# A hybrid diffusion trunk in split-precision matmuls: some low parts of weights made by GpSimd, boundary slabs issued apart, merged chunks split earlier

## The chip, the cores and the metric

The kernel runs on one core of one Trainium2 chip. The metric is device time in microseconds of one execution. Of the kernel before there are three timed runs: 1484.71 us (median), 1484.25 and 1486.94; the profiled execution took 1486.11 us. The engines are called PE (TensorE), DVE (VectorE), ACT (ScalarE), POOL (GpSimd) and SP (SyncE).

## The reference, cut to what matters

Two layers over 384 tokens (256 latent, 128 context), model width 1024, feed-forward width 2816, all float32. Each layer:

```python
mod = silu(cond) @ w_mod + b_mod                      # sh1, sc1, g1, sh2, sc2, g2
h = rmsnorm(x, g_mix) * (1 + sc1) + sh1
q, k, v, u, gb, gc, pv, gates = project(h @ w_in)     # gates: sigmoid, 4 x 1024
br = stack([attention_a, short_conv, attention_c, pool_mix])
proj = einsum('btkc,kcd->btkd', br, w_br)
x = x + g1 * (sum(gates * proj, axis=2) @ w_o)
h2 = rmsnorm(x, g_ffn) * (1 + sc2) + sh2
a, b = split(h2 @ w_gu, 2)
x = x + g2 * ((silu(a) * b) @ w_down)
```

## The kernel before

**Units and slabs.** Activations are kept transposed: 128 channels of a chunk on the partitions, 384 tokens along the free axis. The weights of a layer are cut into 176 units, in the order of work: 0 to 27 projections, 28 to 91 gates and branch projections, 92 to 99 output projection (N_O = 92), 100 to 143 feed-forward a and b (N_F = 100), 144 to 175 down (N_D = 144). A unit makes 128 output channels and contracts over K chunks of 128 (K is 8; 4 for branch projections; 6, 6, 5, 5 in down). Two units share a slab of weights, loaded by SP into `raw`, a ring of four slabs.

**Split precision.** Each float32 operand is a high part and a low part in the fast float32 format, and each product is three matmuls (`product`, L757 to L761). Of a unit's weights, ACT makes the high part (`split` of ACT, L1067, the copy at L1074) and DVE the low part, raw minus high (`split` of DVE, L1311, at L1316). Both go into rings of four units, `w_hi` and `w_lo`, three units ahead of PE (LOOKAHEAD = 3). ACT waits for PE to be done with unit n - 4, DVE waits for the high part, PE waits for the low part (`lo_ready`), and SP waits for the low part of a slab's last unit before it loads over that slab.

**Order.** Every engine runs its own list in order. For each unit n, ACT's `slot` does split(n + 3), then the hooks of n, then `post` (what reads the bank of n); DVE's `slot` (L1593) does split(n + 3), the hooks, and the steps before and after the split. Output units and down units evict first. Hooks are laid out by `plan` (L128). Those that matter here, all only in layer 0, for the modulation of layer 1:

- `load_next` (ACT, L1157): waits until DVE is through with a piece (`dot_both`), then issues the load of the piece after next into `mod_t`. `dot_next` (DVE, L1413): two products of 1024 elements with a running sum (L1422). They sit in every second unit from 105 on, down to unit 171.
- `load_tail_next` (ACT, L1164): three loads of 1 MB, two DMAs each, into `tail_h0`, `tail_h1` and `tail_w`. All three are hooks of unit N_D + 4 = 148. PE uses them after unit 175.

**Norms.** Ahead of units 0 and 100 stands a norm: PE sums squares, POOL takes the power (`rms`), PE broadcasts it; then, chunk by chunk, DVE makes `nx` (L1560) and `nf` (L1565), ACT `h_hi` (L1229), DVE `h_lo` (L1321). PE works off units n, n + 1, n + 2 together, a chunk of `h` at a time (`three_units`, L795), after it has waited for all three low parts of weights. The high and low part of the fourth unit (3 or 103) are made in the slot of the first, so behind the norm on ACT and DVE.

**Merging.** The gated branch projections are added up in `merged`: DVE multiplies, POOL adds (`merge`, L1745). After the last of four branches, behind a loop of two passes over units 60 to 75, ACT and DVE split the eight chunks of `merged` into `br_hi` and `br_lo` (L1278, L1670), and the output units use them chunk by chunk.

**POOL** has the window sums of the pool branch (L1728, L1734, L1742), the merges (L1753), the sums of squares (`add_square`, L1711), a few small powers, and is idle for the rest.

Of the kernel before, what the change touches and what calls it, by code (L numbers as in the profile page):

```python
# [35 lines left out]
DC = D // P  # L36
# [91 lines left out]
def plan():  # L128
# [97 lines left out]
    for x, at in enumerate((2, 4, 6, 8, 10, 12)):  # L226
        hooks[AC + at - 2].insert(0, ("load", x))
        hooks[AC + at].append(("mod", x))
        hooks[AC + at + 1].insert(0, ("sel", x))

# [17 lines left out]
    hooks[base["down"] + 4] += [("load_tail_next", x) for x in range(3)]  # L248
# [11 lines left out]
assert U % RING == 0 and S % RING == 0  # L260

# [36 lines left out]
def program(nc, io, sizes):  # L298
    with ExitStack() as ctx:
# [189 lines left out]
        lo_ready = signal("lo_ready", U, before=8)  # L489
# [123 lines left out]

        def run_hooks(engine, l, n, it, hook, takes, mid):
# [35 lines left out]
        def _(sp):  # L650
            def slab(l, s, it=0, per=0):
# [5 lines left out]
                sp.wait_ge(*lo_ready(l, LAST_UNIT[before] - wrap + it * (2 * per)))  # L657
# [93 lines left out]
        def _(pe):  # L751
# [43 lines left out]
            def three_units(l, n, chunk_ready, chunks=range(DC)):  # L795

                if chunks[0] == 0:
                    for m in range(n, n + 3):
                        pe.wait_ge(*lo_ready(l, m))
# [45 lines left out]
            def hook(l, what, i, it):  # L845
# [85 lines left out]
                elif what == "pool":  # L931
# [3 lines left out]
                    pe.wait_ge(*lo_ready(l, n + 4))  # L935
# [48 lines left out]
            with pe.Fori(0, DEPTH) as l:  # L984
# [14 lines left out]
                with pe.Fori(0, 2) as it:  # L999
# [66 lines left out]
        def _(act):  # L1066
# [58 lines left out]

            def square(l, k):
# [9 lines left out]
            def hook(l, what, i, it):  # L1136
# [27 lines left out]
                elif what == "load_tail_next":  # L1164
# [3 lines left out]
                             tail_in[i].sem)  # L1168
                elif what == "kout":
# [63 lines left out]
            def slot(l, n, it=0, per=0):  # L1233
# [4 lines left out]
                else:  # L1238
# [28 lines left out]
            for n in range(LOOKAHEAD):  # L1267
                split(0, n)
# [3 lines left out]
            with act.Fori(0, DEPTH) as l:  # L1272
                for n in range(0, N_AC):
                    slot(l, n)
                with act.Fori(0, 2) as it:
                    for n in range(N_AC, N_AC + 16):
                        slot(l, n, it, 16)
                for d in range(DC):  # L1278
                    act.wait_ge(*merge_done(l, 16 + d))
                    act.mul(br_hi[:, d, :], merged[:, d, :], 0.5).then_inc(merged_hi.sem, 1)  # L1280
# [27 lines left out]
        def _(dve):  # L1308
            chain = Steps(dve_step, sizes, "dve")

            def split(l, n, it=0, per=0):  # L1311

                dve.wait_ge(*hi_ready(l, n + it * per))
# [84 lines left out]

            def mod_columns(c, src, t, b, summed, done):
# [7 lines left out]
            def hook(l, what, i, it):  # L1407
# [5 lines left out]
                elif what == "dot_next":  # L1413
# [12 lines left out]
                    if i % 2:  # L1426
# [4 lines left out]
                            .then_inc(dot_ready.sem, 1)  # L1431
                elif what == "stat":
# [228 lines left out]
            with dve.Fori(0, DEPTH) as l:  # L1661
# [3 lines left out]
                with dve.Fori(0, 2) as it:  # L1665
                    chain.enter("branches", it)
                    for n in range(N_AC, N_AC + 16):
                        slot(l, n, it, 16)
                    chain.leave(2)
                for d in range(DC):  # L1670
                    dve.wait_ge(*merged_hi(l, d))
                    lo_part(br_lo[:, d, :], merged[:, d, :], br_hi[:, d, :], 0.5).then_inc(merged_split.sem, 1)
# [35 lines left out]
        def _(pool):  # L1708
# [49 lines left out]

            pool.wait_ge(*chain.made(pool.memset(exponent[:, :], -0.5)))
            for k in range(DC):  # L1760
                add_square(0, k - 8)
            rms(0, 0)
            pool.wait_ge(*loaded_all(0, 0))
            with pool.Fori(0, DEPTH) as l:
# [68 lines left out]
```

## Time and profile before

| | |
|---|---|
| runs | 1484.71 us median (1484.25 to 1486.94) |
| profiled execution | 1486.11 us, span 1484.4 us |
| PE | 1438.8 us busy, 97% of the span |
| DVE | 870.6 us, 59% |
| ACT | 589.2 us, 40% |
| POOL | 177.6 us, 12% |
| mean granted clock of TensorE | 0.990 |

The times in the rows below count from the start of the span. In the timeline a row that stands for several instructions has their number behind an x; the time in front of the engine is how long they took, and square brackets say how long the engine had been idle and who ended that. PE's matmuls overlap: one of 384 columns is begun every 0.17 us, though each is shown with 0.33 us.

### The profile page before, as it was taken

What the parts mean: (1) busy time and instruction counts of PE and PEld (TensorE: products, weight loads), DVE (VectorE), ACT (ScalarE), POOL (GpSimd) and SP (SyncE); (2) the same over time, 40 slices, a digit from 0 to 9 for tenths busy, and PEclk for the clock granted to TensorE, in tenths of its full rate; (3) what the DMA queues carried; (4) which work ended last, traced back from release to release, by engine and by line L of the source; (5) the groups of instructions that cost most, each with busy time, mean ns of one, the idle gap of its engine ahead of it and who ended that gap; (6) DMA issues with size and microseconds to landing.
All of it is one profiled execution on the core that took longest, in us unless ns stands there. A gap on an engine that the chain in (4) does not pass through costs nothing.

```text
span 1484.4 us, 26130 instructions
## 1 busy us (share of the span) xinstructions
PE 1438.8 (97%) x9053; PEld 1378.3 (93%) x9053; DVE 870.6 (59%) x1609; ACT 589.2 (40%) x1082; POOL 177.6 (12%) x173
## 2 busy tenths in 40 slices
PE   5999999999999999998998999999999999999998
PEld 4899999998988999998988999999999989999998
DVE  3776666543444877776776866665453674455433
ACT  3544454532333433332244454544332453333322
POOL 2220020111222000000012201101131300000000
PEclk7999999999999999999999999999999999999999
DMA  9732123256766555547663322242344724332341
GB/s 312 217 121 86 57 86 114 86 180 204 222 217 198 185 184 178 190 152 244 212 189 107 115 86 67 80 132 91 104 130 139 255 86 142 125 129 90 114 131 50
DMA packets 208909, 215.58 MB, mean 145 GB/s; under 512 B 7897, under 2 KB 202777, under 8 KB 208665
## 3 DMA queue, kind: packets, MB, share of 16 engines
q1 hardware_dynamic: 178616, 168.50, 36.1%
q10 hardware_dynamic: 29760, 44.57, 9.1%
q8 instruction: 62, 1.02, 0.3%
q0 software_dynamic: 416, 1.05, 0.2%
q14 instruction: 55, 0.44, 0.1%
HBM read 211.98 MB, written 2.11 MB: 144 GB/s over the span
## 4 chain that ended last, share of the span: by engine, by line
PE 76%; DVE 8%; issue 7%; ACT 3%; ACTq 2%; DMA 2%; DVEq 0%; POOL 0%; POOLq 0%
PE bank L759 23%; PE bank L760 22%; PE bank L761 22%; DVE unread L1422 4%; ACT w_hi L1074 3%; PE tr L928 2%; PE sc L904 2%; PE tr L913 2%; DVE w_lo L1316 2%; PE sc L830 1%; PE tr L860 1%; DVE ff_f L1348 1%; ACTq L629 1%; DMA mod_t<-in_w_mod_t 1%; ACTq L636 1%
## 5 line engine op out<-in xcount | busy, mean ns | idle before, releaser
L759 PE MATMUL bank<-h_hi,w_lo 128*128 128x384 f32 x1664 | 568.3, 342 | 10.9 <-DVE h_lo L1321 6.9
L761 PE MATMUL bank<-h_hi,w_hi 128*128 128x384 f32 x1664 | 558.4, 336 | 0.0
L760 PE MATMUL bank<-h_lo,w_hi 128*128 128x384 f32 x1664 | 558.1, 335 | 0.0
L1316 DVE TENSOR_TENSOR w_lo<-raw,w_hi 128x1024 fp32r<-128x1024 f32 (+3 forms) x352 | 385.0, 1097 | 294.1 <-ACT w_hi L1074 293.9
L1074 ACT CAST w_hi<-raw 128x1024 fp32r<-128x1024 f32 (+3 forms) x352 | 322.4, 922 | 130.6 <-PE bank L761 108.3
L759 PEld LDWEIGHTS bank<-h_hi,w_lo 128*128 128x128 f32 x1664 | 313.8, 189 | 23.2 <-issue 12.5
L760 PEld LDWEIGHTS bank<-h_lo,w_hi 128*128 128x128 f32 x1664 | 314.0, 189 | 0.0
L761 PEld LDWEIGHTS bank<-h_hi,w_hi 128*128 128x128 f32 x1664 | 313.7, 189 | 0.0
L759 PE MATMUL bank<-br_hi,w_lo 128*128 128x384 f32 (+1 forms) x384 | 131.9, 343 | 3.3 <-DVE br_lo L1322 3.3
L761 PE MATMUL bank<-br_hi,w_hi 128*128 128x384 f32 (+1 forms) x384 | 128.6, 335 | 0.0
L760 PE MATMUL bank<-br_lo,w_hi 128*128 128x384 f32 (+1 forms) x384 | 128.4, 334 | 0.0
L759 PE MATMUL bank<-f_hi,w_lo 128*128 128x384 f32 x352 | 119.2, 339 | 8.6 <-DVE w_lo L1316 8.6
L760 PE MATMUL bank<-f_lo,w_hi 128*128 128x384 f32 x352 | 118.4, 336 | 0.0
L761 PE MATMUL bank<-f_hi,w_hi 128*128 128x384 f32 x352 | 118.4, 336 | 0.0
L1753 POOL TENSOR_TENSOR merged<-merged,gate_t 128x384 f32<-128x384 f32 x48 | 69.5, 1458 | 386.4 <-DVE gate_t L1364 386.4
L1189 ACT ACTIVATE prob<-sc,st,q_rs 128x384 f32<-128x384 f32 (+1 forms) x96 | 56.6, 596 | 100.3 <-DVE st L1499 50.2
L1422 DVE SCALAR_TENSOR_TENSOR unread<-mod_t,cond_all 128x1024 bf16<-128x1024 f32 x68 | 83.0, 1221 | 2.6 <-DMA mod_t<-in_w_mod_t 1.4
L759 PEld LDWEIGHTS bank<-br_hi,w_lo 128*128 128x128 f32 x384 | 72.1, 188 | 8.6 <-issue 4.7
L1086 ACT ACTIVATE f_hi<-ff_f 128x384 f32 (+1 forms) x44 | 23.1, 525 | 136.4 <-DVE ff_f L1348 136.4
L759 PEld LDWEIGHTS bank<-f_hi,w_lo 128*128 128x128 f32 x352 | 66.7, 190 | 10.3 <-DVE w_lo L1316 10.2
L760 PEld LDWEIGHTS bank<-br_lo,w_hi 128*128 128x128 f32 x384 | 72.2, 188 | 0.0
L761 PEld LDWEIGHTS bank<-br_hi,w_hi 128*128 128x128 f32 x384 | 72.1, 188 | 0.0
(191 smaller groups left out, 1292.0 us busy)
## 6 DMA issues: line engine op xcount, KB each, us to landing
raw<-in_w_in SPq DMA_DIRECT2D x120, 512.0 KB, 4.6
raw<-in_w_gate_up SPq DMA_DIRECT2D x88, 512.0 KB, 4.4
raw<-in_w_down SPq DMA_DIRECT2D x48, 384.0 KB, 3.7
mod_t<-in_w_mod_t ACTq DMA_DIRECT2D x34, 512.0 KB, 3.4
raw<-in_w_branch SPq DMA_DIRECT2D x64, 256.0 KB, 3.7
mod_w<-in_w_mod ACTq DMA_DIRECT2D x32, 512.0 KB, 4.9
raw<-in_w_out SPq DMA_DIRECT2D x16, 512.0 KB, 4.5
start_w<-in_w_mod SPq DMA_DIRECT2D x12, 512.0 KB, 8.7
```

The lines of the kernel that those rows point to most:

```text
L759: pe.matmul(out, w[1], r[0], start=start, stop=False)
L760: pe.matmul(out, w[0], r[1], start=False, stop=False)
L761: return pe.matmul(out, w[0], r[0], start=False, stop=stop)
L904: ins = pe.matmul(sc[:, g, nk * n:nk * n + nk], q_[a, 4 * m + c, P * t:P * t + P], k_[a, ks], start=r == 0, stop=r == 2)
L913: ins = pe.transpose(tr[:, g, P * b:P * b + P], prob[:, i % 2, g, P * b:P * b + P], ident)
L928: ins = pe.matmul(tr[64 * g:64 * g + 64, 0, to], vals[:, m, v, 64 * g:64 * g + 64], prob_t[:, i % 2, g, b + n, :], start=b == 0, stop=v == ...
L1074: act.copy(to, src).then_inc(hi_ready.sem, 1)
L1086: act.mul(f_hi[:, c, :].rearrange("p a t -> p (a t)"), ff_f[:, i % 2, :], 0.5).then_inc(ff_hi.sem, 1)
L1189: ins = act.activation(prob[:, i % 2, g, nk * n:nk * n + nk], sc[:, g, nk * n:nk * n + nk], ACT.Exp, scale=q_rs[:, 2 + 4 * m + c, r:r + 1] ...
L1316: dve.tensor_tensor(to, src, hi.bitcast(F32), ALU.subtract).then_inc(lo_ready.sem, 1)
L1422: dve.scalar_tensor_tensor(unread[:, :], mod_t[:, i % 2, :], 1.0, cond_all[:, c, :], ALU.mult, ALU.mult, accum_out=dot_sums[:, i % 2, c:c ...
L1753: pool.tensor_tensor(m, m, gate_t[:, d % 4, :], ALU.add).then_inc(merge_done.sem, 1)
```

## The change

Five things change.

1. POOL makes the low part of 21 units of each layer in place of DVE: 3, 99, every fourth from 103 to 143 and every fourth from 147 to 175 (all have n % 4 = 3). It waits for the high part and for DVE's low part of the unit before. PE and SP wait on a signal of their own for them (`pool_lo`). PE gets explicit waits for bank readers that were implied by DVE's order.
2. ACT makes the high part of unit 3 and of unit 103 ahead of the norm, not in the slot behind it.
3. The three `load_tail_next` move from unit 148 to units 150, 156 and 162.
4. Chunks 0 to 3 of `merged` are split in the slots of units 84 to 87, in the second pass; chunks 4 to 7 stay behind it.
5. The loop of two passes is written out on PE, ACT and DVE.

```diff
+    for d in range(4):
+        hooks[AC + 8 + d].append(("merged", d))
...
-    hooks[base["down"] + 4] += [("load_tail_next", x) for x in range(3)]
+    for x in range(3):
+        hooks[base["down"] + 6 + 6 * x].append(("load_tail_next", x))
...
+POOL_UNITS = [3, N_F - 1] + list(range(N_F + 3, N_D, 4)) + list(range(N_D + 3, U, 4))
...
@@ SP, slab
-                sp.wait_ge(*lo_ready(l, LAST_UNIT[before] - wrap + it * (2 * per)))
+                n = LAST_UNIT[before]
+                if n in POOL_AT:
+                    sp.wait_ge(*pool_done(l, n - wrap, it, 2 * per))
+                else:
+                    sp.wait_ge(*low_done(l, n - wrap, it, 2 * per))
...
@@ PE, unit
-                pe.wait_ge(*lo_ready(l, n + it * per))
+                if n in POOL_UNITS:
+                    pe.wait_ge(*pool_done(l, n, it, per))
+                    if n == N_F + 3:
+                        pe.wait_ge(*late_ready(l, 3))
+                    elif u["kind"] == "b":
+                        pe.wait_ge(*ff_prod(l, u["i"] - 2 + it * 4))
+                else:
+                    pe.wait_ge(*low_done(l, n, it, per))
...
@@ ACT
+            def merged_chunk(l, d):
+                act.wait_ge(*merge_done(l, 16 + d))
+                act.mul(br_hi[:, d, :], merged[:, d, :], 0.5).then_inc(merged_hi.sem, 1)
...
-                else:
+                elif n not in (0, N_F):
                     split(l, n + LOOKAHEAD, it, per)
...
+                split(l, N_F + 3)
                 norm(l, 1)
...
+                    split(l + 1, 3)
                     norm(l + 1, 0)
...
@@ DVE, split
+                if n in POOL_UNITS:
+                    return
...
@@ POOL
+            def low(l, n, it=0):
+                pool.wait_ge(*hi_ready(l, n + it * 8))
+                pool.wait_ge(*low_done(l, n - 1, it, 8))
+                to, src = weights_of(n, w_lo)
+                hi, _ = weights_of(n, w_hi)
+                pool.tensor_tensor(to, src, hi.bitcast(F32), ALU.subtract).then_inc(pool_lo.sem, 1)
...
                 for k in range(8):
+                    if k == 3:
+                        low(l, N_F - 1)
                     add_square(l, k)
                 rms(l, 1)
-                for k in range(8, 16):
+                low(l, N_F + 3)
+                with pool.Fori(0, 4) as it:
+                    for n in (N_F + 7, N_F + 11):
+                        low(l, n, it)
+                for n in (N_F + 39, N_F + 43):
+                    low(l, n)
+                for k in range(8, 16, 2):
+                    low(l, N_D + 4 * (k - 8) + 3)
+                    low(l, N_D + 4 * (k - 8) + 7)
                     add_square(l, k)
+                    add_square(l, k + 1)
                 with pool.If(l < DEPTH - 1):
                     rms(l + 1, 0)
+                    low(l + 1, 3)
```

At the start, `low(0, 3)` follows `rms(0, 0)` on POOL, and ACT splits units 0 to 3 ahead of the first norm.

## Rows read from the trace of the kernel before

**Rows 1.** Waits of PE: engine, line, waited for: us, times, longest us

```profile
PE bank L759 <- DVE w_lo L1316: 12.2, 6, 5.4
```

**Rows 2.** Timeline of PE: start, us, engine, line; idle time before, releaser

```profile
439.27 0.45 PE L759 MATMUL bank<-br_hi,w_lo 128*128 128x384 f32 x1 [1.66 <-DVE br_lo L1322]
...
480.89 0.44 PE L759 MATMUL bank<-h_hi,w_lo 128*128 128x384 f32 x1 [1.01 <-DVE h_lo L1321]
...
792.96 0.44 PE L759 MATMUL bank<-h_hi,w_lo 128*128 128x384 f32 x1 [3.62 <-DVE w_lo L1316]
```

**Rows 3.** Stretches: length, then PE, PEld, DVE, ACT, POOL busy, PEclk, DMA, GB/s

```profile
691.50:699.00 7.50, 5.13 (x18) 5.08 (x18) 4.92 (x9) 2.62 (x4) 0.00 (x0) 0.55 1.08 363
787.00:798.00 11.00, 7.38 (x34) 7.06 (x33) 5.48 (x11) 5.78 (x9) 0.21 (x1) 0.84 0.45 130
```

**Rows 4.** Timeline: high parts, first matmuls of units 107 and 143, layer 0

```profile
501.10 1.04 ACT L1074 CAST w_hi<-raw 128x1024 fp32r<-128x1024 f32 x1
...
510.20 0.33 PE L759 MATMUL bank<-h_hi,w_lo 128*128 128x384 f32 x1
...
657.35 1.03 ACT L1074 CAST w_hi<-raw 128x1024 fp32r<-128x1024 f32 x1
...
659.96 0.33 PE L759 MATMUL bank<-h_hi,w_lo 128*128 128x384 f32 x1
```

**Rows 5.** Timeline: the same for unit 143 of layer 1

```profile
1369.22 1.04 ACT L1074 CAST w_hi<-raw 128x1024 fp32r<-128x1024 f32 x1
...
1380.39 0.33 PE L759 MATMUL bank<-h_hi,w_lo 128*128 128x384 f32 x1
```

**Rows 6.** Line L1742 (ns min/median/max), and the timeline at 151 us

```profile
L1742 POOL TENSOR_TENSOR ps_b<-ps_b,const x16: 195/202/1184, 153.0 to 941.7; 128x8 f32<-128x8 f32 x16
...
151.03 1.15 DVE L1514 TENSOR_SCALAR prob<-prob,st 128x384 f32<-128x384 f32 x1
...
151.06 0.91 POOL L1728 TENSOR_TENSOR ps_a<-pin 128x431 f32<-128x431 f32 x1 [6.03 <-DVE pin L1529]
```

**Rows 7.** Timeline at 312 us, a merge of POOL beside DVE

```profile
312.46 1.00 POOL L1753 TENSOR_TENSOR merged<-merged,gate_t 128x384 f32<-128x384 f32 x1 [19.28 <-DVE gate_t L1364]
...
312.75 1.80 DVE L1316 TENSOR_TENSOR w_lo<-raw,w_hi 128x1024 fp32r<-128x1024 f32 x1 [0.44 <-ACT w_hi L1074]
```

**Rows 8.** Timeline of DVE: low part of unit 94, layer 0

```profile
436.65 1.29 DVE L1316 TENSOR_TENSOR w_lo<-raw,w_hi 128x1024 fp32r<-128x1024 f32 x1 [0.20 <-ACT w_hi L1074]
```

**Rows 9.** Timeline: first h_hi and h_lo ahead of the feed-forward, layer 0

```profile
479.19 0.99 ACT L1229 ACTIVATE h_hi<-nx,modc,gain 128x256 fp32r<-128x256 f32 x2
...
480.28 0.56 DVE L1321 TENSOR_TENSOR h_lo<-nf,h_hi 128x384 fp32r<-128x384 f32 x1 [0.59 <-ACT h_hi L1229]
```

**Rows 10.** Timeline of DVE at the start: low parts of units 0 to 2, first nf

```profile
24.07 3.48 DVE L1316 TENSOR_TENSOR w_lo<-raw,w_hi 128x1024 fp32r<-128x1024 f32 x3
...
28.25 0.67 DVE L1565 TENSOR_SCALAR nf<-nx,gain,modc 128x256 f32<-128x256 f32 x2
```

**Rows 11.** Timeline: first h_hi and nf of layer 1

```profile
773.64 0.98 ACT L1229 ACTIVATE h_hi<-nx,modc,gain 128x256 fp32r<-128x256 f32 x2 [1.00 <-DVE nx L1560]
...
773.64 0.67 DVE L1565 TENSOR_SCALAR nf<-nx,gain,modc 128x256 f32<-128x256 f32 x2
```

**Rows 12.** Timeline of DVE: low parts of units 131 and 132, layer 0

```profile
589.96 1.23 DVE L1316 TENSOR_TENSOR w_lo<-raw,w_hi 128x1024 fp32r<-128x1024 f32 x1 [0.25 <-ACT w_hi L1074]
...
591.57 1.22 DVE L1316 TENSOR_TENSOR w_lo<-raw,w_hi 128x1024 fp32r<-128x1024 f32 x1
```

**Rows 13.** Timeline of DVE: low parts of units 147 and 148, layer 0

```profile
673.70 1.69 DVE L1316 TENSOR_TENSOR w_lo<-raw,w_hi 128x768 fp32r<-128x768 f32 x2 [0.16 <-ACT w_hi L1074]
```

**Rows 14.** Timeline of ACT around the tail loads, layer 0

```profile
684.12 2.10 ACTq L636 DMA_DIRECT2D tail_h<-in_w_mod  x4
686.39 5.41 ACTq L636 DMA_DIRECT2D tail_w<-in_w_mod  x2
691.99 0.83 ACT L1074 CAST w_hi<-raw 128x768 fp32r<-128x768 f32 x1 [7.40 <-issue]
```

More of the change, by code:

```diff
@@ L260 @@
 assert U % RING == 0 and S % RING == 0
+POOL_UNITS = [3, N_F - 1] + list(range(N_F + 3, N_D, 4)) + list(range(N_D + 3, U, 4))
+POOL_AT = {n: k for k, n in enumerate(POOL_UNITS)}
+NPL = len(POOL_UNITS)
+LO_AT = [n - sum(m <= n for m in POOL_UNITS) for n in range(U)]
 class Signal:
@@ L487, in program @@
         cond_tanh = signal("cond_tanh", 0)
-        lo_ready = signal("lo_ready", U, before=8)
+        lo_ready = signal("lo_ready", U - NPL, before=8)
+        pool_lo = signal("pool_lo", NPL, before=2)
         vec_ready = signal("vec_ready", 1)
@@ L612, in program, with low_done, pool_done @@
         cond_row = nc.dram_tensor("cond_row", (2, D), F32, kind="Internal").ap()
+        def low_done(l, n, it=0, per=0):
+            step = per - (2 if per == 8 else 0)
+            return lo_ready(l, (LO_AT[n] if n >= 0 else LO_AT[n + U] - (U - NPL)) + it * step)
+        def pool_done(l, n, it=0, per=0):
+            return pool_lo(l, (POOL_AT[n] if n >= 0 else POOL_AT[n + U] - NPL) + (it * 2 if per else 0))
         def run_hooks(engine, l, n, it, hook, takes, mid):
@@ L798, in three_units @@
                     for m in range(n, n + 3):
-                        pe.wait_ge(*lo_ready(l, m))
+                        pe.wait_ge(*low_done(l, m))
                 for k in chunks:
@@ L934, in hook @@
                     n = BASE["pv"] + 8 * (i // 2) + i % 2 + 1
-                    pe.wait_ge(*lo_ready(l, n + 4))
+                    pe.wait_ge(*low_done(l, n + 4))
                     for to, at in ((LAT, 16), (CTX, 32 + T_LAT)):
@@ L998, in _ @@
                     after(l, n)
-                with pe.Fori(0, 2) as it:
+                for it in range(2):
                     for n in range(N_AC, N_AC + 16):
@@ L1168, in hook @@
                              tail_in[i].sem)
+                elif what == "merged":
+                    if it:
+                        merged_chunk(l, i)
                 elif what == "kout":
@@ L1266, in _ @@
             start(0)
-            for n in range(LOOKAHEAD):
+            for n in range(LOOKAHEAD + 1):
                 split(0, n)
@@ L1274, in _ @@
                     slot(l, n)
-                with act.Fori(0, 2) as it:
+                for it in range(2):
                     for n in range(N_AC, N_AC + 16):
                         slot(l, n, it, 16)
-                for d in range(DC):
-                    act.wait_ge(*merge_done(l, 16 + d))
-                    act.mul(br_hi[:, d, :], merged[:, d, :], 0.5).then_inc(merged_hi.sem, 1)
+                for d in range(4, DC):
+                    merged_chunk(l, d)
                 for n in range(N_O, N_F):
@@ L1397, in after_split, with merged_chunk @@
                         .then_inc(conv_ready.sem, 1)
+            def merged_chunk(l, d):
+                dve.wait_ge(*merged_hi(l, d))
+                lo_part(br_lo[:, d, :], merged[:, d, :], br_hi[:, d, :], 0.5).then_inc(merged_split.sem, 1)
             def mod_columns(c, src, t, b, summed, done):
@@ L1431, in hook @@
                             .then_inc(dot_ready.sem, 1)
+                elif what == "merged":
+                    if it:
+                        merged_chunk(l, i)
                 elif what == "stat":
@@ L1664, in _ @@
                     slot(l, n)
-                with dve.Fori(0, 2) as it:
-                    chain.enter("branches", it)
+                for it in range(2):
                     for n in range(N_AC, N_AC + 16):
                         slot(l, n, it, 16)
[L1669 to L1672, printed above, removed]
+                for d in range(4, DC):
+                    merged_chunk(l, d)
                 for n in range(N_O, N_F):
@@ L1762, in _ @@
             rms(0, 0)
+            low(0, 3)
             pool.wait_ge(*loaded_all(0, 0))
```

1 line of the change is left out of this document (added).

## Prediction

> **What bounds the kernel now.** I read the page first: TensorE (PE) is busy 97% of the span, so only its idle stretches can give time back. The view of waits says who ends them: 12.2 us in six waits end with a low part of weights made by VectorE (DVE) [rows 1]. Five of them lie in the down stage of layer 0, the longest (5.4 us) before unit 152; the sixth, 3.62 us, is before unit 3 of layer 1 [rows 2], which leaves 12.2 - 5.4 - 3.6 = 3.2 us for the four short ones. The timeline of PE also has 1.66 us before the output projection and 1.01 us before the feed-forward [rows 2], both much the same in layer 1. Last come the stretches around the two long waits: the granted clock is 0.55 and 0.84 of full there [rows 3], part of them at the lower level (1.2 GHz). That costs 7.5 x 0.45 = 3.4 us, less half of the 2.4 us in which PE was idle, so 2.2 us, and 11.0 x 0.16 = 1.8 us.
>
> What feeds PE is a chain ScalarE (ACT, high part) then DVE (low part). In the feed-forward of layer 0, DVE also works on the next layer's modulation (L1422), ACT waits for that before it issues the next load, and the chain is slower than PE. The high part of unit 107 is ready at 502.14 and PE wants it at 510.20, 8.06 us of slack; for unit 143 it is 658.38 and 659.96, 1.58 us [rows 4]. Nine groups of four units take the chain (657.35 - 501.10)/9 = 17.36 us each and PE (659.96 - 510.20)/9 = 16.64. In layer 1 there is no such work and unit 143 has 1380.39 - 1370.26 = 10.1 us [rows 5]. So the change must be judged in layer 0's feed-forward and down stage and at the three norms, where PE waits for DVE directly.
>
> **Two facts that price a GpSimd (POOL) low part.** First its length, which no row shows. POOL's product of 8 elements takes 0.20 us at the median, a merge of 384 elements 1.00 us [rows 6, 7]: (1.00 - 0.20)/376 = 2.13 ns an element, so 1024 elements take 1.00 + 640 x 2.13 = 2.36 us, 768 take 1.82, 640 take 1.55. The window sum of 431 elements took 0.91 [rows 6], which by the same working gives 1.89 us for 1024: lower end. In proportion to 384 elements it is 2.68: upper end. I take 2.36, as the merge has, like the low part, two different tensors as inputs. The Trainium skill (GPSIMD Engine Reference, section 3.1) has 4497 ns for a two-input add of 2048 elements; that would be an estimate of some 2.3 us for 1024 and would lower the sum below by about 1 us.
>
> Second, POOL and DVE shut each other out. A merge ran 312.46 to 313.46; the DVE low part issued at 312.75 took 1.80 us instead of 1.22, ending 1.09 us after the merge [rows 7]. A one-input multiply of DVE, issued 0.03 us before a window sum of POOL, took 1.15 us and ended after it [rows 6]. So a DVE operation with two SBUF inputs, or such a one-input form, stands still until POOL is through: DVE does not win 1.22 us for each unit given away, it can lose more. The Trainium skill speaks against this part of the change (GPSIMD Engine Reference, section 4.1: two-input elementwise work belongs on VectorE, GpSimd being about two times slower). By that factor alone, with no blocking, the sum would be that of rival 1; what makes the difference is in the rows on blocking.
>
> **The change part by part.**
>
> Merged chunks 0 to 3 early. PE now waits to 439.27 for chunk 0 [rows 2]. With it ready, the next limit is the low part of unit 94, done at 436.65 + 1.29 = 437.94 [rows 8], since three_units asks for all three low parts first. Gain 439.27 - 438.00 = 1.27 us a layer, at most 1.66: **-2.55 us** in two layers. The eight operations lie in gate slots of 16.64/4 = 4.2 us and take about half a us each; covered. Unrolling the loops removes register work and branches off the path: 0, with no row for the cost of more code to fetch.
>
> Feed-forward norms. ACT starts h_hi at 479.19, without a pause behind its copy of the fourth late row [rows 9]. The high part of unit 103 now takes that place: 479.19 to 480.24. POOL then holds the port 480.27 to 482.63, just when h_lo, issued at 480.28, is what PE waits for [rows 9]. It ends at 482.63 + 0.42 instead of 480.84: +2.2 us, twice: **+4.4 us** (2 x 1.75 to 2 x 2.5). In this norm DVE makes a chunk in about the time that PE takes for one, so nothing is won back. Without blocking ACT's 0.95 us each remain. DVE no longer splits unit 103 after the norm; PE does not wait there now, so 0.
>
> Start. POOL's low part of unit 3 waits for that of unit 2, which ends at 24.07 + 3.48 = 27.55 [rows 10], and holds the port to 29.95, while the first nf is issued at 28.25: **+1.6 us** (1.15 to 1.9). The path through the modulation rows starts from there, so it is passed on.
>
> Between the layers. ACT is idle for 1.00 us before h_hi at 773.64 [rows 11]; the split of unit 3 fits there. POOL runs 773.62 to 775.98 and holds nf, issued at 773.64 [rows 11]: **+2.2 us** (1.75 to 2.5). In return unit 3 is ready early: PE's wait of 3.62 us goes, which came from ACT and DVE restarting their layer loop, and with its 0.17 of pipeline that is 3.8, and the 1.8 of low clock [rows 2, 3]: **-5.6 us**.
>
> Feed-forward and down of layer 0. In a group DVE makes the low part of unit 131 at 589.96 and that of 132 at 591.57, ending 592.79 [rows 12]. After: POOL 589.96 to 592.32, unit 132 ends 1.09 later, 593.41: the chain gets **longer** by 0.62 us a group, 5.6 in nine. Slack at unit 143 would be 1.58 - 5.6 = -4.0, and POOL needs 2.4 behind the high part, so PE waits for 6.4 us by unit 143, from about unit 123 on (slack falls by 6.48/9 = 0.72 a group now, by 1.34 then: 8.06 - 4 x 1.34 = 2.7 at unit 123). In the down stage the same working gives for 768 elements: before, two low parts take 1.69 from 673.70, to 675.39 [rows 13]; after, 673.70 + 1.82 + 0.68 = 676.20, +0.8, and about +1.0 where an add of squares sits ahead on POOL's queue, +0.65 for 640 elements. Over the seven intervals from 143 to 171: 0.62 + 0.8 + 3 x 0.65 + 2 x 1.0 = 5.4. The tail loads held ACT from 684.12 to 691.80, so the high part of unit 152 came 7.5 late at 691.99 [rows 14]. Set apart, each pair costs ACT 1.05 (four issues in 2.10 [rows 14]), 0.9 of it on the chain, once under POOL's time: +2.3. Sum for the high part of unit 171: 5.6 + 5.4 - 7.5 + 2.3 = +5.8, and POOL's later end behind it +0.9: **+6.7 us** (0.2 with the short POOL time, 12.3 with the long one). PE has no slack of its own here, so the low clock behind the 5.4 us wait is inside the chain's time already. Layer 1: 10 us of slack, 0.
>
> Low clock. Waits of 1.66 us leave the clock up, 3.62 brought it down [rows 2, 3]. The wait before each feed-forward becomes 1.01 + 2.2 = 3.2, between them, nearer the second: I count one of the two, **+1.7 us** (0 to 3.4).
>
> **How the numbers follow.** Against the profiled execution (1486.11 us, span 1484.40): -2.55 + 4.4 + 1.6 + 2.2 - 5.6 + 6.7 + 1.7 = +8.45, 1494.6 us. The median of the runs lies 1.40 lower, so **1493.2 us**. All short ends together give -3.3 + 3.5 + 1.15 + 1.75 - 5.6 + 0.2 = -2.3, or 1482.4; all long ends -2.1 + 5.0 + 1.9 + 2.5 - 5.6 + 12.3 + 3.4 = +17.4, or 1502.1.
>
> **Rivals.** (1) *POOL does not shut out DVE for this form*, or so finely that both go on. Then DVE's chain gets shorter by 0.28 a group (unit 132 could start at 591.29), slack at 143 is 4.1, above 2.4, and no wait arises; the down stage loses its 8.6 us of waits and 2.2 of low clock and keeps perhaps 1.5; norms +1.9, merged -2.55, between the layers -5.6: -15.6, or **1469.1 us**. Against it: rows 6 and 7. It decides as soon as a low part of DVE beside POOL keeps 1.22 us. (2) *POOL is short* (under 1.9 us): the loss in feed-forward vanishes, **1482.4 us**. (3) *The tail loads cost the same apart*: the last pair took 5.41 us for two issues [rows 14]; if that is the queue and not the bunching, 7.5 us come back, **1501 us**. It is the case in which that part doesn't do what it says.
>
> Chances: forecast with its long end 0.56, (1) 0.24, (2) 0.14, (3) 0.06. The range 1467 to 1501 leaves out the long ends and little else. A measurement of this kernel can tell about 0.2% (3 us) from no change. Faster by more: (1) and some of (2), 0.33; within: 0.10; slower: 0.57.
>
> **What would show it.** Right: POOL low parts of 2.3 to 2.4 us; DVE low parts beside them of 2.2 us instead of 1.22; PE waits on POOL from about unit 123 of layer 0 on, none in layer 1's loop; before each feed-forward a wait of 3.2 us instead of 1.01; the waits of 3.62 and 5.4 us gone. Wrong: DVE undisturbed beside POOL, or slack of unit 143 at 3 us or more. The prediction fails most if one of these two holds, since blocking carries most of the 16.6 us of losses.

## The result and the profile after

The changed kernel took **1499.59 us** (median of four runs, 1496.58 to 1501.69) against 1484.62 for the kernel before: ratio 1.0102, interval 1.0089 to 1.0116. It is 1.0% slower. The profiled execution took 1497.83 us with a span of 1496.1, 11.7 us longer than before.

The page's first part, the busy times (us, share of the span, instructions), shows the trade that was made:

```profile
PE 1442.5 (96%) x9053; PEld 1380.7 (92%) x9053; DVE 855.3 (57%) x1567; ACT 589.6 (39%) x1082; POOL 266.3 (18%) x215
```

POOL works 88.7 us more, DVE only 15.3 us less, though 42 low parts went over, which at 1.22 us and less would be some 45 us. DVE's remaining operations got longer. The same is in the costliest groups; the mean of DVE's low parts is now 1155 ns, and it was 1095 ns with none on POOL (the first experiment below):

```profile
L1357 DVE TENSOR_TENSOR w_lo<-raw,w_hi 128x1024 fp32r<-128x1024 f32 (+3 forms) x310 | 357.6, 1155 | 295.8 <-ACT w_hi L1104 295.6
L1811 POOL TENSOR_TENSOR w_lo<-raw,w_hi 128x1024 fp32r<-128x1024 f32 (+2 forms) x42 | 90.3, 2149 | 424.5 <-ACT w_hi L1104 418.1 <-DVE w_lo L1357 6.3
```

The waits of PE (releaser: us, times, longest), which answer to [rows 1]: the 12.2 us of waits on DVE's low parts are down to 1.5, and 13.5 us on POOL's low parts stand in their place.

```profile
PE bank L782 <- DVE h_lo L1362: 15.1, 5, 4.6
PE bank L782 <- POOL w_lo L1811: 13.5, 12, 1.9
...
PE bank L782 <- DVE w_lo L1357: 1.5, 2, 1.0
```

**The norm ahead of the feed-forward** (timeline, layer 0), which answers to [rows 2, 9]. POOL starts 0.83 us ahead of `h_lo`, `h_lo` takes 1.93 instead of 0.56 and ends 0.4 behind POOL. PE's wait is 3.33 instead of 1.01, and its first matmul takes 0.69 instead of 0.44: the clock falls to its lower level (granted 0.59 over the 4 us from 483.5, where it was 1.00 from 480 to 485 before).

```profile
481.38 2.34 POOL L1811 TENSOR_TENSOR w_lo<-raw,w_hi 128x1024 fp32r<-128x1024 f32 x1 [3.14 <-ACT w_hi L1104]
482.21 1.93 DVE L1362 TENSOR_TENSOR h_lo<-nf,h_hi 128x384 fp32r<-128x384 f32 x1 [1.54 <-ACT h_hi L1267]
...
484.20 0.69 PE L782 MATMUL bank<-h_hi,w_lo 128*128 128x384 f32 x1 [3.33 <-DVE h_lo L1362]
```

**A group of the feed-forward** (timeline, layer 0), which answers to [rows 12]. One DVE low part is gone, and the next takes 2.30 instead of 1.22, for it stands still until POOL is through at 600.50.

```profile
598.12 2.38 POOL L1811 TENSOR_TENSOR w_lo<-raw,w_hi 128x1024 fp32r<-128x1024 f32 x1 [15.60 <-ACT w_hi L1104]
...
599.28 2.30 DVE L1357 TENSOR_TENSOR w_lo<-raw,w_hi 128x1024 fp32r<-128x1024 f32 x1 [0.38 <-ACT w_hi L1104]
```

**The chain over the whole feed-forward**, which answers to [rows 4]: the high parts of units 107 and 143, then PE's first wait on POOL, before unit 123, and one of the down stage, before unit 147.

```profile
505.96 1.03 ACT L1104 CAST w_hi<-raw 128x1024 fp32r<-128x1024 f32 x1
...
668.60 1.04 ACT L1104 CAST w_hi<-raw 128x1024 fp32r<-128x1024 f32 x1
```
```profile
582.72 0.43 PE L782 MATMUL bank<-h_hi,w_lo 128*128 128x384 f32 x1 [0.98 <-POOL w_lo L1811]
...
687.72 0.44 PE L782 MATMUL bank<-f_hi,w_lo 128*128 128x384 f32 x1 [1.60 <-POOL w_lo L1811]
```

(668.60 - 505.96)/9 = 18.07 us a group; before it was 17.36.

**Between the layers**, which answers to [rows 2, 11]: POOL holds `nf` for two microseconds, the first matmul comes after a wait of 3.72 us instead of 1.74 and at the lower level (granted 0.50 from 788.9 to 793, before 1.00 from 775 to 780), and the wait before unit 3 is 0.84 instead of 3.62, now of PE's own ("issue").

```profile
785.22 2.69 DVE L1614 TENSOR_SCALAR nf<-nx,gain,modc 128x256 f32<-128x256 f32 x2
...
788.90 0.69 PE L782 MATMUL bank<-h_hi,w_lo 128*128 128x384 f32 x1 [3.72 <-DVE h_lo L1362]
...
805.23 0.43 PE L782 MATMUL bank<-h_hi,w_lo 128*128 128x384 f32 x1 [0.84 <-issue]
```

### The profile page after: what moved, and what is told of

Read it like the earlier page. It is cut to its first block, busy times and chain, and to the rows that moved or that the text cites. A ratio compares the mean times of both kernels' runs of the same rounds, so it can differ in the third digit from the quotient of the medians.

```text
span 1496.1 us, 26081 instructions
## 1 busy us (share of the span) xinstructions
PE 1442.5 (96%) x9053; PEld 1380.7 (92%) x9053; DVE 855.3 (57%) x1567; ACT 589.6 (39%) x1082; POOL 266.3 (18%) x215
## 4 chain that ended last, share of the span: by engine, by line
PE 78%; issue 7%; DVE 7%; ACT 4%; DMA 1%; ACTq 1%; POOL 1%; DVEq 0%; POOLq 0%
PE bank L782 24%; PE bank L784 22%; PE bank L783 22%; DVE unread L1468 4%; ACT w_hi L1104 3%; PE tr L958 2%; PE sc L934 2%; PE tr L943 2%; PE sc L860 1%; DVE w_lo L1357 1%; PE tr L890 1%; POOL w_lo L1811 1%; DVE ff_f L1389 1%; ACTq L648 1%; DMA mod_w<-in_w_mod 1%
## 5 line engine op out<-in xcount | busy, mean ns | idle before, releaser
L1357 DVE TENSOR_TENSOR w_lo<-raw,w_hi 128x1024 fp32r<-128x1024 f32 (+3 forms) x310 | 357.6, 1155 | 295.8 <-ACT w_hi L1104 295.6
L1811 POOL TENSOR_TENSOR w_lo<-raw,w_hi 128x1024 fp32r<-128x1024 f32 (+2 forms) x42 | 90.3, 2149 | 424.5 <-ACT w_hi L1104 418.1
L782 PE MATMUL bank<-br_hi,w_lo 128*128 128x384 f32 x384 | 131.9, 343 | 1.5 <-DVE w_lo L1357 1.5
L784 PE MATMUL bank<-br_hi,w_hi 128*128 128x384 f32 x384 | 128.6, 335 | 0.0
L783 PE MATMUL bank<-br_lo,w_hi 128*128 128x384 f32 x384 | 128.4, 334 | 0.0
```

Of the source, the lines that this page charges most:

```text
L782: pe.matmul(out, w[1], r[0], start=start, stop=False)
L783: pe.matmul(out, w[0], r[1], start=False, stop=False)
L784: return pe.matmul(out, w[0], r[0], start=False, stop=stop)
L1357: dve.tensor_tensor(to, src, hi.bitcast(F32), ALU.subtract).then_inc(lo_ready.sem, 1)
L1811: pool.tensor_tensor(to, src, hi.bitcast(F32), ALU.subtract).then_inc(pool_lo.sem, 1)
```

## Where the time went, stage by stage

For both kernels I took the begin of each unit's first matmul, counted from the start of the span. The table gives how much later a point is reached after the change, and what each stage added.

| up to the start of | later by | added by the stage | forecast |
|---|---|---|---|
| layer 0, unit 3 | 2.00 | +2.00, start | +1.6 |
| unit 76 | 1.62 | -0.36, a DMA wait | 0 |
| unit 95 | 0.99 | -0.63, merged | -1.27 |
| unit 100 | 3.31 | +2.32, norm | +2.2 |
| unit 107 | 4.81 | +1.50, low clock | +1.7, once for both norms |
| unit 143 | 12.36 | +7.55, feed-forward | +6.4 |
| unit 171 | 11.56 | -0.80, down | +0.3 |
| layer 1, unit 0 | 13.55 | +1.99, norm | +2.2 |
| unit 28 | 10.70 | -2.85, wait and low clock | -5.6 |
| unit 95 | 9.45 | -1.25, merged | -1.27 |
| unit 100 | 11.77 | +2.32, norm | +2.2 |
| end | 11.72 | -0.05 | 0 |

The down stage's -0.80 has the 5.4 us wait that went, with its low clock, and the waits on POOL that came.

## The experiments

My theory was that POOL's low part costs what it makes DVE stand still, and that its place decides. The rivals were that the length of POOL's own operation or the mere order of work costs the time, and that the loss has another source among the five edits.

The eleven kernels were measured in three sets, and the kernel before anew with each: 1483.71 us with "All but GpSimd's part" and the kernels with POOL behind the norm, with idle work and with the same order; 1486.39 with the place within a group, unit 3 early and the layers written out; 1485.00 with the loads alone and the last two. Each ratio is to the kernel before of its own set. A difference of two medians from different sets is uncertain by some 2 to 3 us, so where it matters, what the traces show stands beside it.

### All but GpSimd's part

```diff
-POOL_UNITS = [3, N_F - 1] + list(range(N_F + 3, N_D, 4)) + list(range(N_D + 3, U, 4))
+POOL_UNITS = []
@@ ACT: units 3 and 103 split behind the norm again
```

> The change without its GpSimd part: all low parts by VectorE and the high parts of units 3 and 103 behind the norms, as before; tail loads apart, merged chunks 0 to 3 early, loops written out. Theory (the loss is GpSimd shutting out VectorE): the gains of the rest stand alone, about 2 us at the output projection and 6 at the tail loads, so 1476 to 1478 us, with unit 143 of layer 0 at 1.6 us of slack as before and a wait of 1.0 us ahead of each feed-forward. Rival (the written-out loops and the new placing cost the time, GpSimd is nearly free): 1490 us or more.

**1477.93 us** (1477.25 to 1478.89), ratio 0.9958 (0.9943 to 0.9973): faster than before. So edits 3 to 5 gain about 6 us, and POOL's part with the early high parts costs 1499.6 - 1477.9 = 21.7 us (22.1 by the traces). In the down stage the long wait is gone. Short ones of this kind are left, and the wait between the layers is nearly as long as before (3.30 us for 3.62):

```profile
695.77 0.44 PE L782 MATMUL bank<-f_hi,w_lo 128*128 128x384 f32 x1 [0.86 <-DVE w_lo L1355]
...
783.86 0.44 PE L782 MATMUL bank<-h_hi,w_lo 128*128 128x384 f32 x1 [3.30 <-DVE w_lo L1355]
```

### The loads alone

```diff
@@ kernel before, plan
-    hooks[base["down"] + 4] += [("load_tail_next", x) for x in range(3)]
+    for x in range(3):
+        hooks[base["down"] + 6 + 6 * x].append(("load_tail_next", x))
```

> The kernel before with one edit: the three tail loads hang on units 150, 156 and 162 instead of 148. Theory: the 5.4 us wait before unit 152 and its low clock go, 7.5 us, and the chain takes back about 2 by unit 171: 5.3 us, 1479.3 us (1478 to 1481) against 1484.6. Rival (the loads cost the queue the same apart, and the gain seen with the other changes is that of the merged chunks and written-out passes): 1483 us or more.

**1479.95 us** (1476.39 to 1481.69), ratio 0.9964 (0.9951 to 0.9976). From unit 143 to 155 it gains 7.3 us, and is 5.3 ahead by the end of the layer; another 0.9 goes behind the wait before unit 3, where the clock stays low for longer. Rival (3) of the prediction, that the queue takes its time however the loads are spread, falls. The timeline of ACT shows a pair issued in 0.95 us and the high part 0.63 behind it, where [rows 14] have 7.5 us for six issues:

```profile
690.15 0.95 ACTq L637 DMA_DIRECT2D tail_h<-in_w_mod  x2
691.30 0.53 ACT L1135 ACTIVATE x_sq<-x 128x384 f32<-128x384 f32 x1 [0.56 <-issue]
691.73 0.82 ACT L1075 CAST w_hi<-raw 128x768 fp32r<-128x768 f32 x1
```

### POOL's low parts of units 3 and 103 after the norm

```diff
@@ changed kernel, POOL; the same ahead of low(0, 3) and low(l + 1, 3)
+                pool.wait_ge(*h_ready(l, 15))
                 low(l, N_F + 3)
```

> The changed kernel with one more wait: GpSimd begins the low parts of units 3 and 103 only when VectorE has made the last h_lo of the norm; ScalarE still makes their high parts ahead of it. Theory: the wait of 3.4 us ahead of each feed-forward falls to 2.0 (ScalarE's 0.95 us stays), the one at the start loses 2 us, the one between the layers about 2, and times at the low clock behind them go; 9 us less than the changed kernel, about 1490 us. Rival (ScalarE's early high part makes the waits long): within 2 us of the changed kernel, waits ahead of the feed-forwards stay at 3.4 us.

**1491.61 us** (1490.41 to 1492.9), ratio 1.0055 (1.0038 to 1.0072): 8 us come back (7.4 in the profiled executions) by moving four operations of POOL alone, two in each layer. Each feed-forward norm gives back 1.4 us, the one between the layers 2.0, the start 2.8, of which some is the spread of the start. `h_lo` takes 0.56 again, and PE's wait is 1.96: 0.95 more than before, which is ACT's high part of unit 103. The clock still falls in layer 0, and in layer 1 PE loses 1.0 us before unit 103, where DVE's last modulation columns (`modc`) now come late:

```profile
479.17 0.56 DVE L1362 TENSOR_TENSOR h_lo<-nf,h_hi 128x384 fp32r<-128x384 f32 x1 [1.54 <-ACT h_hi L1267]
...
479.78 0.65 PE L782 MATMUL bank<-h_hi,w_lo 128*128 128x384 f32 x1 [1.96 <-DVE h_lo L1362]
```

### POOL idle work beside DVE, nothing taken from DVE

```diff
@@ kernel before, POOL, behind DVE's low part of 107, 111, ... 143
+                    pool.tensor_tensor(idle_out[:, :], const[:, 0:DC * P], const[:, 4:DC * P + 4], ALU.subtract)
```

> The kernel before, with ten subtractions of 1024 elements a layer added on GpSimd, one behind VectorE's low part of units 107, 111 to 143, into a place that nobody reads. Nobody waits for them but the first square of the down stage. Theory (a GpSimd instruction shuts out VectorE for its whole length): each holds the next low part until 3.55 us behind the high part of unit 4m+3, the chain of layer 0 gets 1.8 us longer a group, some 17 us in ten; about 1501 us, nothing in layer 1. Rival (only the greater length of a GpSimd low part counted, because PE waited for it): as before, 1484.6 us.

**1499.42 us** (1498.05 to 1500.82), ratio 1.0107 (1.0089 to 1.0126). Ten subtractions a layer that nobody reads cost as much as the whole change, 15.7 us by the medians and 12.2 in the profiled executions. All of it arises in layer 0, where a group takes 18.77 us instead of 17.36; 1.8 us more a group had been expected, and it is 1.4. The timeline shows why: the low part of DVE beside it takes 2.79 instead of 1.22, and ends 1.07 behind POOL.

```profile
596.19 1.90 POOL L1804 TENSOR_TENSOR idle_out<-const 128x1024 fp32r<-128x1024 f32 x1 [16.86 <-DVE w_lo L1322]
...
596.37 2.79 DVE L1322 TENSOR_TENSOR w_lo<-raw,w_hi 128x1024 fp32r<-128x1024 f32 x1
```

Against a chain of dependencies (the rival) this is plain: DVE waits for nothing of POOL's here (ACT's first square of the down stage waits for the last of the ten). The Trainium skill (Trainium Architecture — The Big Picture, "What this means for kernel authors") calls the pair of ports that DVE and GpSimd share an exclusive lock and no split of bandwidth; this trace agrees.

### The same order of work without POOL

```diff
@@ kernel before: high parts of 3 and 103 by ACT ahead of the norm, low parts by DVE at its end
+                split(l, N_F + 3)
                 norm(l, 1)
```

> The kernel before, with the high part of units 3 and 103 made by ScalarE ahead of the norm, and the low part by VectorE right behind its norm (behind the late columns for 103). No GpSimd, no other part of the change. Theory: 0.95 us more ahead of each feed-forward; between the layers the wait of 3.6 us before unit 3 shrinks to about 1 and the low clock behind it goes, -2.8 - 1.8; in sum about -2.7 us, 1482 us. Rival (ScalarE's early high part explains the long waits of the changed kernel): 2.3 us more ahead of each feed-forward, about 1485 us.

**1487.37 us** (1482.15 to 1490.25), ratio 1.0023 (1.0009 to 1.0037): 5 us above what was expected; the runs spread over 8 us. Two things had been left out. PE does not find unit 3 ready at once, though it is: it needs 2.42 us for itself, and the clock is low behind it as before; together that is 3.1 us of the 4.6 that should have come back. And the clock falls behind one of two equal waits, for 1.5 us: granted 1.00 from 480 to 485, 0.66 from 1199 to 1204. PE's first matmul of unit 3, then those behind the feed-forward norms of layers 0 and 1:

```profile
790.73 0.68 PE L759 MATMUL bank<-h_hi,w_lo 128*128 128x384 f32 x1 [2.42 <-issue]
```
```profile
481.26 0.44 PE L759 MATMUL bank<-h_hi,w_lo 128*128 128x384 f32 x1 [1.96 <-DVE h_lo L1323]
...
1199.78 0.66 PE L759 MATMUL bank<-h_hi,w_lo 128*128 128x384 f32 x1 [1.96 <-DVE h_lo L1323]
```

### The place of POOL's low part within a group

Two kernels on top of the one with all but GpSimd's part; they differ only in which units go to POOL, and both give it ten low parts a layer. Both also have SP's loop over the feed-forward's slabs written out and another form of PE's wait for the readers of a bank (not shown).

```diff
-POOL_UNITS = []
+POOL_UNITS = list(range(N_F + 5, N_D, 4))      # first kernel: 105, 109, ... 141
+POOL_UNITS = list(range(N_F + 7, N_D, 4))      # second kernel: 107, 111, ... 143, as in the change
```

> The kernel with all changes but GpSimd's, and on top of it POOL makes the low part of units 105, 109, ... 141 of the feed-forward of both layers and of no others. Of the four units of a group this is the one behind which DVE's list has an operation that does not stand still for it, or has slack; the next low part of DVE comes a full high part of ACT later. Theory (POOL and DVE shut each other out, so what counts is which operations of DVE fall under POOL's 2.39 us): the chain of a group gets shorter than the 17.36 us of before, to about 16.9, slack at unit 143 of layer 0 rises from 1.6 to about 6 us, no PE wait on POOL in the feed-forward, and of the 6.5 us of waits that the down stage still has with the other changes most is gone: 1473 us (1470 to 1476) against 1478 without it. Rival (any low part on POOL makes the chain longer by the blocked time, 0.6 to 0.7 us a group, wherever it sits): PE waits on POOL from about unit 123 on, and the time is that of the kernel with units 107, 111, ... 143 in its stead, 1485 us.

> The kernel with all changes but GpSimd's, and on top of it POOL makes the low part of units 107, 111, ... 143 of the feed-forward of both layers, which are the units that the change chose, and of no others (none in the norms, none in the down stage). Theory: this is the part that costs the change its 7.5 us in the feed-forward of layer 0. The group takes 18.1 us instead of 17.4, PE waits on POOL from about unit 123 on, PE arrives at unit 144 7 us late; some of that is given back by the down stage, whose 6.5 us of waits on DVE are then filled: 1484 to 1486 us against 1478 without it. Rival (the loss of the feed-forward and down stage comes from the down stage's POOL parts): no more than 1479 us.

**1474.69 us** (1471.18 to 1476.68), ratio 0.9922 (0.9896 to 0.9947), and **1485.42 us** (1483.3 to 1489.19), ratio 1.0000 (0.9987 to 1.0013). The two are 10.7 us apart, in one set, for the same work in the same number of operations. Against the kernel without it, 1477.93 of an earlier set, one place gains 3.2 us and the other costs 7.5; by the ratios it is 5 and 6. The traces bear out the signs: the first is 3.1 us quicker from unit 143 to 171 and no different from 107 to 143, the second 7.5 us slower from unit 107 to 143. The intervals, from the high parts of units 107 and 143 in the timeline of ACT, first kernel:

```profile
500.10 1.04 ACT L1102 CAST w_hi<-raw 128x1024 fp32r<-128x1024 f32 x1
...
652.33 1.04 ACT L1102 CAST w_hi<-raw 128x1024 fp32r<-128x1024 f32 x1
```

That is 152.23/9 = 16.91 us a group; the second has (661.32 - 498.62)/9 = 18.08 and six PE waits on POOL, 6.0 us. Since the changed kernel, with SP's loop as it was, has 18.07, writing that loop out did nothing there. In the first, PE waits on no low part of POOL, and the waits of the down stage begin only with unit 163. Blocking is still there, but falls on another operation, `f_lo`, which takes 2.04 instead of 0.56, ahead of the group's next low part rather than as part of it:

```profile
577.42 2.40 POOL L1807 TENSOR_TENSOR w_lo<-raw,w_hi 128x1024 fp32r<-128x1024 f32 x1 [14.63 <-ACT w_hi L1102]
...
578.19 2.04 DVE L1359 SCALAR_TENSOR_TENSOR f_lo<-ff_f,f_hi 128x384 f32 x1 [0.86 <-ACT f_hi L1114]
580.16 1.21 DVE L1353 TENSOR_TENSOR w_lo<-raw,w_hi 128x1024 fp32r<-128x1024 f32 x1
```

DVE loses 1.5 us there and saves 1.22 (before, this unit's low part was DVE's), so its work is no less. That the chain still shortens by 0.44 us comes from the product `ff_f`, which in the kernel without POOL's part stands behind that low part:

```profile
576.26 0.56 DVE L1412 SCALAR_TENSOR_TENSOR ff_s<-ff_t,bank 128x384 f32<-128x384 f32 x1 [1.28 <-ACT ff_t L1154]
577.20 1.22 DVE L1355 TENSOR_TENSOR w_lo<-raw,w_hi 128x1024 fp32r<-128x1024 f32 x1 [0.38 <-ACT w_hi L1104]
578.34 0.55 DVE L1387 TENSOR_TENSOR ff_f<-ff_s,bank 128x384 f32<-128x384 f32 x1
```

In the first kernel `ff_s` is at 576.32 and `ff_f` follows at 576.79. ACT needs `ff_f` for `f_hi`, behind which it makes the next high part: at 577.91 instead of 579.46. DVE then reaches its next low part 3.84 us after `ff_s` (580.16) instead of 4.26 (580.52), the hold of `f_lo` included. This is read from the timeline and was not tested by itself.

### Unit 3 early between the layers

```diff
@@ kernel with all but GpSimd's part; ACT, then DVE
+                    split(l + 1, 3)
                     norm(l + 1, 0)
...
                     norm(l + 1, 0)
+                    split(l + 1, 3)
```

> The kernel with all changes but GpSimd's, and between the layers ACT makes the high part of unit 3 ahead of the norm and DVE its low part at the norm's end, both ahead of their jump back. Unit 103 stays as it is. Theory: PE has a jump back of its own, of 2.4 us with its waits, behind the three units of the norm. So the wait before unit 3 goes from 3.6 to about 2.4 us, less 0.95 paid in the norm, and the low clock behind it stays: 1477.5 us (1476 to 1479) against 1478. Rival (PE's own restart is hidden and only the weights are late): the wait goes down to 0.2 us, and with the clock the gain is 3.4 + 1.8 - 0.95 = 4.3: 1473.7 us.

**1476.23 us** (1476.08 to 1478.72), ratio 0.9944 (0.9922 to 0.9965). The low part is ready at 780.80, and PE starts at 784.12:

```profile
779.58 1.22 DVE L1357 TENSOR_TENSOR w_lo<-raw,w_hi 128x1024 fp32r<-128x1024 f32 x1
...
784.12 0.68 PE L782 MATMUL bank<-h_hi,w_lo 128*128 128x384 f32 x1 [2.25 <-issue]
```

So a wait of 3.3 became one of 2.25, in which PE waits for nothing that the profile shows. The clock is low behind it as before. The rival (PE finds it ready) falls.

### The layers written out

```diff
@@ kernel with all but GpSimd's part, on all five engines
-            with pe.Fori(0, DEPTH) as l:
+            for l in range(DEPTH):
...
-                with pe.If(l < DEPTH - 1):
+                for _ in once(pe, l):
```

With the loop goes every condition on the layer, also the one around `load_next` and `dot_next`, which stands inside the groups of the feed-forward and in the down stage on ACT and DVE.

> The kernel with all changes but GpSimd's, with the loop over the two layers written out on every engine, so that no engine jumps back between the layers; the instructions that compute are the same. Theory: the wait of 3.6 us before unit 3 of layer 1 and the low clock behind it (1.8 us) come from ACT, DVE and PE each jumping back there, one behind the other. It shrinks to under 1 us: 1472.5 us (1471 to 1475) against 1478. Rival: the wait is the order of the work alone (ACT starts the high part of unit 3 after the eight h_hi of the norm, DVE its low part after that), so it stays above 2.5 us, the clock falls there as before, and the time is 1477 to 1478.

**1467.63 us** (1466.63 to 1468.29), ratio 0.9879 (0.9859 to 0.9899): 10 us less than with the loop, with the same arithmetic. Two gains, of which I had only the first. Between the layers ACT goes from its last `h_hi` (up to 773.33) to the high part of unit 3 without a pause, where it had 1.78 us of "issue" before; the wait before unit 3 is gone, and the granted clock from 775 to 783 is 1.00. DVE's own pause, from the end of the high part at 780.42 to its low part at 782.58 with the loop, is gone too. That is 5.0 us: 3.4 up to unit 3, and 1.7 of low clock behind it.

```profile
771.23 2.10 ACT L1267 ACTIVATE h_hi<-nx,modc,gain 128x256 fp32r<-128x256 f32 x4 [1.48 <-DVE nx L1607]
773.24 1.03 ACT L1104 CAST w_hi<-raw 128x1024 fp32r<-128x1024 f32 x1
```
```profile
775.00:783.00 8.00, 8.00 (x51) 7.94 (x50) 6.22 (x10) 6.28 (x10) 1.38 (x1) 1.00 0.77 227
```

(Columns of the last as in [rows 3].) For comparison, ACT at the same place in the kernel with the loop:

```profile
776.61 0.99 ACT L1267 ACTIVATE h_hi<-nx,modc,gain 128x256 fp32r<-128x256 f32 x2 [0.18 <-DVE nx L1607]
779.37 1.05 ACT L1104 CAST w_hi<-raw 128x1024 fp32r<-128x1024 f32 x1 [1.78 <-issue]
```

The second gain is in the feed-forward of layer 0: high parts of 107 and 143 at 500.06 and 653.40, 17.04 us a group instead of 17.35, though its own loop is unchanged. That gives unit 143 3.2 us of slack behind its low part instead of 0.4, and all waits of the down stage on low parts (5.9 us) are gone. One microsecond is lost again in layer 1, where PE now waits for the low part of unit 94, held by a merge as in the section below on merged chunks. The kernel has 2412 instructions fewer (23564 of 25976), with the same count of matmuls and of DVE, ACT and POOL operations; so what shrank is registers, branches and the like that stand between them: the jumps, the conditions on the layer inside the groups, and the wait targets worked out from the layer. Which of them gives the 0.3 us a group was not separated. The Trainium skill (Runtime: NRT & Kernel Launch, "Instruction fetch mechanics") says that a taken branch to a place outside the fetched window stalls the engine for a fetch, and this agrees with the pauses between the layers, but no run here shows the fetch itself.

### Both together, and the whole change written out

```diff
@@ layers written out
+POOL_UNITS = list(range(N_F + 5, N_D, 4))      # one kernel
+POOL_UNITS = [3, N_F - 1] + list(range(N_F + 3, N_D, 4)) + list(range(N_D + 3, U, 4))   # the other: the whole change
```

> The kernel with all changes but GpSimd's, the layers written out, and POOL making the low part of units 105, 109, ... 141 of the feed-forward. Theory: POOL's help in that place shortens the chain of ACT and DVE, which only counts while PE waits for it. With the layers written out no wait on that chain is left (slack of unit 143 3.2 us, of unit 171 1.1 us), so the same step that gave 3.2 us before gives nothing now: 1467.6 us (1466.5 to 1468.7), with slack at unit 143 above 8 us. Rival (the help is worth its 3 us whatever else is done): 1464.5 us.

> The whole change, GpSimd's 21 units a layer included, with the layers written out. Theory: GpSimd's part costs about as much as in the loop, since it is DVE that stands still. Written out, a group takes 17.76 us instead of 18.07, so slack falls by 1.12 a group from 8.0 - 2.6, which makes 4.7 us of PE waits in the feed-forward of layer 0 and some 5 in the down stage; start 2.1, norms 4.6, low clock 1.5, tail norm 2.0: 19.9 us above the 1467.6 of the kernel without it, 1487.5 us (1485 to 1490). The wait before unit 3 of layer 1 is gone. Rival (GpSimd's loss is mostly that its parts use up the slack that loop control leaves): 1480 us or less.

The first, which has SP's feed-forward loop written out as well: **1467.33 us** (1466.95 to 1468.34), ratio 0.9884 (0.9869 to 0.9900), no different from 1467.63 without POOL. The high part of unit 143 is there at 648.19 and PE uses it at 656.74. The slack is large and worth nothing, since no wait was left for it. The second: **1489.89 us** (1488.9 to 1491.41), ratio 1.0035 (1.0023 to 1.0047); (665.76 - 506.07)/9 = 17.74 us a group where 17.76 was expected. POOL's part costs 22.3 us there, as against 21.7 in the loop (medians of different sets; 23.9 and 22.1 by the traces, up to unit 171 of layer 1), so its price does not hang on loop control. Both feed-forward norms have a wait of 3.34 and a low clock behind it. Waits of PE in this kernel:

```profile
PE bank L782 <- DVE h_lo L1362: 15.3, 5, 4.6
PE bank L782 <- POOL w_lo L1809: 8.3, 10, 1.6
```

## Why the prediction was right, and which steps failed

The forecast was 1493.2 us with a range of 1467 to 1501, slower as the likeliest. Side and range held, the upper end (1501) with 1.4 us to spare; the point was 6.4 us low. Half of that, 3.3 us, is in the sum, which came to 8.45 where 11.72 was measured. The other half is how the profiled execution stands to the median: before it lay 1.40 above it, after 1.76 below.

**Bound and chain.** Right. The chain of ACT and DVE decides the feed-forward of layer 0, and layer 1 shows nothing (its loop added 0.0).

**POOL's length.** Medians of 2.40 us for 1024 elements (forecast 2.36), 1.83 for 768 (1.82), 1.56 for 640 (1.55). The working from the merge [rows 6, 7] held. The lower end, given as 1.89 (its own working gives some 1.90), was a real case too: the idle subtraction took 1.90. Like the window sum it has one tensor as input; that this makes the difference was not tested.

**Blocking.** Right, and the step that carried the forecast. DVE's low part 2.26 to 2.35; group +0.71 (forecast +0.62); first PE wait on POOL at unit 123; feed-forward and down stage together +6.75 against +6.7. Within it, the feed-forward cost 1.2 more and the down stage 1.1 less. Rivals (1) and (2) fall by the idle subtraction and by POOL's length.

**Norms.** +2.32, +2.32, +1.99 against +2.2 each. Moving POOL behind them gave back 1.37, 1.38 and 2.00. The 0.95 left at each feed-forward is ACT's high part of unit 103, as the sum had it, and needs no POOL: the same order without it costs 0.95 too.

**Start.** Forecast +1.6, measured +2.0. The first `nf` pair took 2.20 instead of 0.67, so 1.5 us is the hold; the rest is within the spread of the start:

```profile
28.51 2.35 POOL L1811 TENSOR_TENSOR w_lo<-raw,w_hi 128x1024 fp32r<-128x1024 f32 x1 [1.69 <-DVE w_lo L1357]
...
29.06 2.20 DVE L1614 TENSOR_SCALAR nf<-nx,gain,modc 128x256 f32<-128x256 f32 x2
```

**Merged chunks, mis-sized.** Forecast -1.27 a layer, measured -0.63 in layer 0. I had said that the low part of unit 94 is the next limit, at 437.94, and took its 1.29 us from the row of before [rows 8]. It is itself held by POOL's merges, 1.86 us instead, and PE waits for it:

```profile
436.24 2.81 POOL L1799 TENSOR_TENSOR merged<-merged,gate_t 128x384 f32<-128x384 f32 x2 [2.81 <-DVE gate_t L1405]
...
438.27 1.86 DVE L1357 TENSOR_TENSOR w_lo<-raw,w_hi 128x1024 fp32r<-128x1024 f32 x1 [0.44 <-ACT w_hi L1104]
...
440.26 0.44 PE L782 MATMUL bank<-br_hi,w_lo 128*128 128x384 f32 x1 [1.03 <-DVE w_lo L1357]
```

I had used blocking for the operations that the change adds, and not for those that are there already. In layer 1 the gain was 1.25.

**Unit 3 of layer 1, the step that failed.** Forecast -5.6, measured -2.85. "PE's wait of 3.62 us goes" named ACT and DVE restarting their loop and missed that PE restarts its own: 0.84 us of "issue" remained, and 2.25 to 2.42 where PE got there sooner, so 2.8 us came back and not 3.8. The low clock behind that wait did go, for 1.6 us (forecast 1.8). But the longer wait in the norm, 3.72 us, brought the clock down earlier, behind unit 0, for 1.5 us, and the sum counted such a loss for the two feed-forwards alone: -2.8 - 1.6 + 1.5 = -2.9. The granted clock there is 0.57 over 8 us from 787:

```profile
787.00:795.00 8.00, 6.10 (x19) 6.10 (x20) 7.75 (x20) 3.68 (x8) 0.83 (x1) 0.57 0.49 132
```

**Low clock.** Right by luck of the count: one of the two feed-forward norms (+1.50 in layer 0, 0 in layer 1). With the layers written out both had it, behind the same 3.3 us.

**A wrong label.** [Rows 12] name the low parts at 589.96 and 591.57 as those of units 131 and 132; by the order of operations they are those of 127 and 128. The pattern repeats every four units, and no number of the sum hangs on it.

## What to carry to other kernels

Before giving an operation to the idle engine, write beside it which operations of DVE fall under its whole length, and who waits for those: here the same ten operations a layer made 10.7 us of difference by their place alone, and four others under norms cost 7 to 8. A long wait at the turn of a loop should be looked at on each engine: making the data ready early only uncovers the next engine's own pause, while writing the loop out took all of them at once. And slack that a help makes is worth something only as long as a wait stands behind it.

## What had not been expected of the hardware

- A subtraction of 1024 elements on POOL took 2.34 to 2.41 us (one 2.50) with inputs from two tensors and 1.90, all twenty of them, with both from one tensor.
- The loop over the layers, with its conditions, cost 0.3 us in each group of 17 us in layer 0, away from the loop's turn, and at the turn a pause of 1.8 us on ACT, 2.2 on DVE and up to 2.4 on PE.
- Equal waits of PE leave the clock at its upper level (2.4 GHz) or bring it to the lower (1.2 GHz): 1.96 us did both within one execution (granted 1.00 and 0.66 over the 5 us around the two), 3.3 us too (0.59 in layer 0 and 1.00 in layer 1 of the changed kernel, over some 4 us behind). The price was 1.5 us each time.
- Kernels whose code is alike up to there begin unit 0 of layer 0 between 28.7 and 31.1 us, and a DMA for the modulation rows makes PE wait 0 to 2.5 us between units 60 and 76. Differences under about 2 us between two single executions were therefore taken from the stage at hand, not from the spans.
